# MLP waits of TensorE moved, large buffers begun at multiples of 512 bytes, and GpSimd's subtraction issued in two halves

### What does this kernel compute?

```python
def _trunk_layer(x, c, ...):
    mod = jax.nn.silu(c) @ w_ada + b_ada
    sh1, sc1, g1, sh2, sc2, g2 = jnp.split(mod[:, None, :], 6, axis=-1)
    h = _rmsnorm(x, norm1_g) * (1.0 + sc1) + sh1
    mix, new_state = _token_mixers(h, ...)        # retention, forgetting attention, differential attention
    x = x + g1 * (mix @ w_out)
    h = _rmsnorm(x, norm2_g) * (1.0 + sc2) + sh2
    x = x + g2 * (jnp.square(jax.nn.relu(h @ w_up)) @ w_down)
    return x, new_state
# D_MODEL = 1024, D_FF = 4096, DEPTH = 2
# in _token_mixers: logf = log_sigmoid(ff + b_forget), where ff = h @ (6 columns of w_in)
```

### Which lines change?

Four edits.

Two large regions of the on-chip memory begin at multiples of 512 bytes, and the stationary operand of the forget gate's product is 32 columns wide where it was 128, with smaller buffers for it. GpSimd subtracts the two halves of a unit in two instructions. TensorE's release of a chunk's last weight slot moves from the end of `down` to after the first tile of the next `up`. The wait for the last `act_lo` tiles moves, for the first three tiles of `down`, from before the first block of 128 rows (`k`) to before the last of the four.

```diff
+    place[0] = (place[0] + 511) // 512 * 512
     region_x = place[0]
...
+    place[0] = (place[0] + 511) // 512 * 512
     region_a = place[0]
...
-    wf_raw, e = at("wf_raw", [128, 176], F32, e)
-    wf_hi, e = at("wf_hi", [128, 176], F32R, e)
-    wf_lo, e = at("wf_lo", [128, 176], F32R, e)
+    wf_raw, e = at("wf_raw", [128, 80], F32, e)
+    wf_hi, e = at("wf_hi", [128, 80], F32R, e)
+    wf_lo, e = at("wf_lo", [128, 80], F32R, e)
...
-                pool.tensor_tensor(lo, raw[:, uc % 2, 0:width], hi.bitcast(F32), ALU.subtract).then_inc(w_ready, 1)
+                half = width // 2
+                pool.tensor_tensor(lo[:, 0:half], raw[:, uc % 2, 0:half], hi[:, 0:half].bitcast(F32), ALU.subtract)
+                pool.tensor_tensor(lo[:, half:width], raw[:, uc % 2, half:width], hi[:, half:width].bitcast(F32),
+                                   ALU.subtract).then_inc(w_ready, 1)
...
-                            last = mm(ps[:, 6 + g % 2, 0:GW], w[:, 6 * k:6 * k + 128],
+                            last = mm(ps[0:32, 6 + g % 2, 0:GW], w[:, 6 * k:6 * k + 32],
...
                         last.then_inc(up_ps, 1)
-                        if b and g == 0:
-
-                            pe.wait_ge(up_ps, n * 12 + b * 3)
+                        if g == 0:
+                            if b:
+                                pe.wait_ge(up_ps, n * 12 + b * 3)
+                            else:
+                                pe.wait_ge(down_ps, n * 24)
                             pe.sem_inc(w_used, 1)
...
                     if i < 3:
 
-                        pe.wait_ge(up_lo, n * 12 + (11 + g))
+                        pe.wait_ge(up_lo, n * 12 + (3 * g + 4 if first else g + 8))
                     for k in range(FB):
+                        if i < 3 and k == FB - 1:
+                            pe.wait_ge(up_lo, n * 12 + (11 + g))
...
-                pe.wait_ge(down_ps, n * 24 + 24)
-                pe.sem_inc(w_used, 1)
+                if last_one:
+                    pe.wait_ge(down_ps, n * 24 + 24)
+                    pe.sem_inc(w_used, 1)
```

More of the change, by code:

```diff
@@ L2526, in laid_out @@
     wf = i["w_in"][:, :, 7 * 384:7 * 384 + 6].reshape(L, KB, 128, 6).transpose(0, 2, 1, 3).reshape(L, 128, 48)
-    a["w_forget"] = c(np.concatenate([wf, np.zeros((L, 128, 128), np.float32)], 2))
+    a["w_forget"] = c(np.concatenate([wf, np.zeros((L, 128, 32), np.float32)], 2))
     a["b_ada"] = blocks(i["b_ada"])
```

### What does the profiler show before the change?

The page is one execution under the profiler, slowest core; times in us unless marked ns, Lnnn a source line. Parts: engine busy times, 40 slices in busy tenths (PEclk is TensorE's granted clock), DMA queues, the critical chain, the costliest instruction groups (busy, mean ns, idle before and its releaser), DMA issues.

```text
span 3440.1 us, 50000 instructions
## 1 busy us (share of the span) xinstructions
PE 3254.3 (95%) x19286; PEld 2928.3 (85%) x19286; DVE 1730.8 (50%) x3073; ACT 949.0 (28%) x1698; POOL 876.6 (25%) x478
## 2 busy tenths in 40 slices
PE   6999987899999999999999999989999999999998
PEld 3988877566789999999989888966677999999997
DVE  4745356565476555555583542146545633333335
ACT  3142111565351111111131311237534311111112
POOL 1312312121222223222322123212213132232221
PEclk8999998999999999999999999999999999999999
DMA  5513566533212222222222115663331011111112
GB/s 206 180 41 126 166 193 227 172 76 81 55 44 80 86 74 79 84 81 73 76 72 76 33 49 170 208 167 78 70 76 40 29 44 49 43 43 44 47 43 69
DMA packets 135684, 313.64 MB, mean 91 GB/s; under 512 B 52716, under 2 KB 73524, under 8 KB 132448
## 3 DMA queue, kind: packets, MB, share of 16 engines
q1 hardware_dynamic: 90848, 224.38, 22.0%
q10 hardware_dynamic: 44672, 87.03, 7.7%
HBM read 240.24 MB, written 57.90 MB: 87 GB/s over the span
## 4 chain that ended last, share of the span: by engine, by line
PE 80%; DVE 9%; ACTq 4%; DMA 3%; ACT 2%; issue 2%; SPq 1%; DVEq 0%; POOL 0%; POOLq 0%
PE ps L1359 20%; PE ps L1334 19%; PE ps L1275 9%; PE ps L998 6%; PE ps L1054 4%; PE ps L1252 4%; PE ps L1145 3%; PE ps L1188 3%; PE ps L1208 3%; PE ps L980 2%; PE ps L1022 1%; DMA crossed<-straight 1%; DVE act_lo L2372 1%; DVE tn L2002 1%; PE ps L1310 1%
## 5 line engine op out<-in xcount | busy, mean ns | idle before, releaser
L747 POOL CAST w_hi<-raw 128x1024 fp32r<-128x1024 f32 x212 | 230.8, 1089 | 2061.9 <-PEq L1365 489.6
L2187 DVE SCALAR_TENSOR_TENSOR x<-ps,mod,x 128x352 f32<-128x352 f32 (+2 forms) x768 | 353.5, 488 | 423.1 <-PE ps L1359 345.8
L750 POOL TENSOR_TENSOR w_lo<-raw,w_hi 128x1024 fp32r<-128x1024 f32 x212 | 528.1, 2491 | 36.7 <-POOL w_hi L747 36.7
L1359 PE MATMUL ps<-act_hi,w_hi 128*128 128x352 f32 x1536 | 500.9, 326 | 8.4 <-DVE act_lo L2372 8.4
L1359 PE MATMUL ps<-act_lo,w_hi 128*128 128x352 f32 x1536 | 497.9, 324 | 0.0
L1359 PE MATMUL ps<-act_hi,w_lo 128*128 128x352 f32 x1536 | 495.4, 323 | 0.0
L1334 PE MATMUL ps<-h_hi,w_hi 128*128 128x352 f32 x1344 | 434.8, 324 | 10.1 <-DVE x L2187 7.7
L1334 PE MATMUL ps<-h_lo,w_hi 128*128 128x352 f32 x1344 | 431.0, 321 | 0.0
L1334 PE MATMUL ps<-h_hi,w_lo 128*128 128x352 f32 x1344 | 431.0, 321 | 0.0
L1825 ACT ACTIVATE relu_b<-ps,consts 128x352 f32<-128x352 f32 x192 | 106.3, 554 | 1140.5 <-PE ps L1334 1121.0
L1275 PE MATMUL ps<-pT,vb 128*128 128x512 f32 (+5 forms) x1080 | 400.3, 461 | 8.8 <-ACT pT L1739 8.8
(11 more groups left out here) (220 smaller groups left out, 5974.9 us busy)
## 6 DMA issues: line engine op xcount, KB each, us to landing
raw<-in_w SPq DMA_DIRECT2D x212, 512.0 KB, 3.6
ada_next<-in_w_ada SPq DMA_DIRECT2D x48, 512.0 KB, 4.3
ada_w<-in_w_ada SPq DMA_DIRECT2D x24, 512.0 KB, 6.0
kb<-scr_k SPq DMA_DIRECT2D x36, 328.0 KB
kb<-scr_k SPq DMA_DIRECT2D x60, 164.0 KB
qb<-scr_q SPq DMA_DIRECT2D x36, 264.0 KB
ada_nat<-in_w_ada_first SPq DMA_DIRECT2D x8, 1024.0 KB, 20.6
qb<-scr_q SPq DMA_DIRECT2D x60, 132.0 KB
```

The lines of the kernel that those rows point to most:

```text
L747: pool.tensor_copy(hi, raw[:, uc % 2, 0:width]).then_inc(pool_hi, 1)
L750: pool.tensor_tensor(lo, raw[:, uc % 2, 0:width], hi.bitcast(F32), ALU.subtract).then_inc(w_ready, 1)
L1359: last = mm(ps[:, i % 6, 0:GW], w[:, k * 256 + o * 128:k * 256 + o * 128 + 128], (act_lo if low else act_hi)[:, k * T + g * GW:k * T + (g ...
L2187: last = v.scalar_tensor_tensor(xs, ps[:, bank, a - g * GW:b - g * GW], gs, xs, ALU.mult, ALU.add)
```

### What were the times without the change?

| | before |
|---|---|
| median of 3 runs | 3442.34 us (3439.36 to 3443.48) |
| the profiled execution: its own time | 3441.87 us |
| the profiled execution: span of the trace | 3440.1 us |
| TensorE matmul busy | 3254.3 us, 95% of the span |
| VectorE busy | 1730.8 us, 50% |
| ScalarE busy | 949.0 us, 28% |
| GpSimd busy | 876.6 us, 25% |
| mean DMA rate | 91 GB/s |

### What did the forecast say?

In the MLP TensorE was taken as the bound, losing time only at the seams between `up` and `down`. The terms 8.4 + 9.6 + 1 = 19 us came off 3442.3, giving 3423 us, range 3410 to 3434 us.

### What happened to the run time?

The kernel now needs 1.5% less time.

| | before | after |
|---|---|---|
| median | 3440.85 us (4 runs, 3434.1 to 3443.48) | 3389.17 us (4 runs, 3386.93 to 3391.68) |
| ratio, after to before | | 0.9853, 95% interval 0.9836 to 0.987 |
| span of the profiled execution | 3440.1 us | 3385.2 us |
| TensorE's wait for `act_lo` in `down` | 8.4 us | none left |
| pace inside `down`, start to start | 161.8 ns | 159.0 ns |

The account below looks back on a forecast made before the run.

Parts of the forecast that it names:

- For the alignment and the narrower forget gate I count nothing: The 512-byte starts of the two memory regions and the forget gate's 32-column operand were forecast to gain 0 us.
- The drain at the seam from `down` to `up`: TensorE's wait for the chunk's own last tile loses 0.94 us; 0.6 us counted back at 14 seams, 8.4 us.
- The fear that the loop's issue would keep a part: From `down` to `up`, issuing the loop's next round may still cost part of the gap, so 0.6 us counted.
- The wait for the last `act_lo` at the seam from `up` to `down`: `down`'s third tile loses 0.66 us, 16 times, 10.6 us; moved wait or halved subtraction suffices, 9.6 us counted.
- Elsewhere VectorE may gain some 1 us: Outside the seams, shorter GpSimd instructions give VectorE some 1 us, less the cost of 212 more GpSimd instructions.
- The strongest way to the slow side: Halved subtraction delays `w_lo` about 0.6 us at 48 units outside the MLP, seams keep their cost: about 3470 us.

### Why was the prediction wrong: it left out the pace inside the tiles?

The forecast was 3423 us, 19 us below before, with a range of 3410 to 3434; measured were 3389.17 us against 3440.85, a gain of 51.7 us. In the MLP, `up` and `down` are its two products; a seam is the passage from one to the other, and the pace is the mean time from start to start of two matmuls inside them. The direction and the mechanism at both seams were right. The sum missed one term altogether and had three too small. The parts of the change were also run alone; measured beside them, the kernel before took 3439.21 us, and 3439.14 beside the shift by 32 bytes.

- **"For the alignment and the narrower forget gate I count nothing": the step that failed.** No reason was given for the nothing. The buffers that `down` reads, `act_hi` and `act_lo`, began at byte 156256, 32 past a multiple of 64. Its matmuls started 161.8 ns apart, those of `up`, of the same shape, 159.2, in the same trace. With the alignment alone (and a narrower forget gate) the kernel took 3426.41 us against 3439.21, 12.8 us less, and the pace of `down` fell to 159.3. Beginning the region that holds the two buffers 32 bytes further on, with no other edit, gave 10.2 us and the same pace. At 2.8 ns for each of 4,608 matmuls the term is 13 us.
- **The drain at the seam from `down` to `up`, counted at 0.6 of 0.94 us: mechanism right, size too small.** There TensorE waited for its own last tile before it signalled a free weight slot. The fear that the loop's issue would keep a part did not come true. With the two waits moved and nothing else, the starts at all 14 seams went to 0.161 us; the term is 12.4 us where 8.4 had been counted. The trace names VectorE as what ended the gap, and it was indeed not the cause, since VectorE's work there was unchanged. Where the loop over the chunks is left, the seam had lost 0.70 us, where it is entered 0.81 to 0.82, and from one round to the next 0.92 to 0.96, so the loop's issue was probably part of the gap; it is hidden too, once TensorE may run ahead.
- **The wait for the last `act_lo` at the seam from `up` to `down`, counted at 9.6 us: near.** It was 11.0 us. VectorE makes `act_lo`, the low part of `down`'s operand, and GpSimd's subtraction held it up. That either the moved wait or the halved subtraction is enough, and that the gains don't add, was right: the moved waits alone and the halves alone each took the stall away, and with the subtraction in one piece the changed kernel still ran `down` without a stop. So these 11.0 us stand in two of the three parts measured alone, 12.8 + 18.5 + 26.8 = 58.1 us. Less one 11.0 that makes 47.1 us; the 4.6 us to the measured 51.7 are within the intervals of these runs, and no run says where they come from.
- **"Elsewhere VectorE may gain some 1 us": too small.** With the halves alone the kernel gained 18.5 us, of which the seam is 11.0; taken out of the finished change they cost 5.8 us of time (8.5 us of the traces' spans). So 6 to 8 us of the halves' gain lie outside the MLP's seams. They are in the norms, where TensorE waits for VectorE and VectorE for GpSimd. From the trace before to the one after, the waits for `rb` (a norm's sums of squares) and `h_lo` (the low part of its output) fell by 10.4 us in all, 6.1 of them between the changed kernel with the subtraction in one piece and in two. All that lies outside `up` and `down` came to 14.9 us between the two traces; the 6 us or so that the halves don't explain are not traced to a part; the four runs of the kernel before differ by 9 us among themselves.
- **The strongest way to the slow side, `w_lo` late outside the MLP, did not happen.** GpSimd's busy time grew by 75 us and TensorE's waits for `w_lo`, the low part of the weights, went from 11.6 to 11.8 us in all; with the halves alone they were 14.6.

The norm ahead of the first layer's MLP shows that fourth term. Timeline of the kernel before:

```profile
985.34 0.52 DVE L1989 TENSOR_TENSOR rb<-rb,relu_b 128x352 f32<-128x352 f32 x1
...
987.73 2.46 POOL L750 TENSOR_TENSOR w_lo<-raw,w_hi 128x1024 fp32r<-128x1024 f32 x1 [0.17 <-POOL w_hi L747]
987.85 0.57 DVE L2187 SCALAR_TENSOR_TENSOR x<-ps,mod,x 128x352 f32<-128x352 f32 x1
988.35 2.22 DVE L1989 TENSOR_TENSOR rb<-rb,relu_b 128x352 f32<-128x352 f32 x1
...
991.78 2.40 POOL L750 TENSOR_TENSOR w_lo<-raw,w_hi 128x1024 fp32r<-128x1024 f32 x1 [0.17 <-POOL w_hi L747]
...
992.40 2.16 DVE L1989 TENSOR_TENSOR rb<-rb,relu_b 128x352 f32<-128x352 f32 x1
...
994.62 0.86 PE L847 MATMUL ps<-rb,mean_of 128*128 128x352 f32 x2 [2.55 <-DVE rb L1989]
```

The same place in the kernel after:

```profile
984.28 1.36 POOL L753 TENSOR_TENSOR w_lo<-raw,w_hi 128x512 fp32r<-128x512 f32 x1 [0.17 <-POOL w_hi L749]
...
984.90 1.12 DVE L1999 TENSOR_TENSOR rb<-rb,relu_b 128x352 f32<-128x352 f32 x1
...
989.03 0.86 PE L852 MATMUL ps<-rb,mean_of 128*128 128x352 f32 x2 [0.43 <-DVE rb L1999]
```

VectorE's addition of two buffers takes 2.2 us instead of 0.5 where it meets a whole subtraction of GpSimd, and ends 0.4 us after it; beside a half it takes 1.1. TensorE waits 2.55 us for the result, and 0.43 in the kernel after. The halves do this: at the same place it waits 0.42 us with the halves alone, and 2.59 in the changed kernel with the subtraction in one piece. The update of `x`, which reads one of its two tensors from PSUM (the memory that TensorE writes to) and the other from SBUF (the main on-chip memory), runs beside the same subtraction in its usual 0.57 us. The Trainium skill (SBUF — State Buffer, Who interferes with whom) says that a VectorE instruction with two inputs in SBUF contends with a GpSimd instruction that reads SBUF, and one with at most one SBUF input does not, outside VectorE's modes that use two ports. Both kinds of row here agree: 2.22 us beside the subtraction for the first kind, 0.57 for the second.

The main cause of the measured gain is the two moved waits: 26.8 us by themselves, 23.4 of it at the two seams (12.4 + 11.0). Behind them come the start address of `down`'s operand (10.2 us with the shift by 32 bytes alone, 13 us by the pace) and, outside the seams, the halved subtraction (6 to 8 us).

### What carries over to other kernels?

Ahead of a forecast, compare the start-to-start time of equal matmuls in different stages: `down` at 161.8 beside `up` at 159.2 ns, one shape and one granted clock (1.00 in the stretches read), was a cost in plain sight, and 4,608 small differences (13 us) weigh more than 16 large gaps (11.0 us). What causes such a difference takes a run of its own. A wait of TensorE for its own last result cost 0.70 to 0.96 us a time here; where it only frees a buffer, put it behind the next tile. Where a long GpSimd instruction stretches two-input instructions of VectorE on which something waits, cut it in two, and expect the gain wherever such a wait stands, not only where you found it.

### What did the runs show of the hardware?

The start address of the moving operand (the one that is streamed through TensorE) changed the pace of 128x352 fp32r matmuls that read `act_hi` and `act_lo`. All starts inside these buffers lie multiples of 128 bytes apart, so one remainder holds for every matmul of a kernel, and the pace was:

| start of the buffer | kernel | ns a matmul in `down` |
|---|---|---|
| 32 past a multiple of 64 (96 past one of 128) | before, and with the moved waits or the halves alone | 161.8, 161.7, 161.7 |
| 64 past a multiple of 128 | the change, shifted by 64 bytes | 160.2 |
| a multiple of 128, not of 256 | before, shifted by 32 bytes | 159.3 |
| a multiple of 512 | the alignment alone; the whole change | 159.3, 159.0 |

A multiple of 128 did as well as one of 512 (159.3 each in the otherwise unchanged kernel), and `up` had 159.0 ns with the moved waits alone, where `h` still began 128 past a multiple of 512, as in the whole change, where it begins at one. What stays open is why: the output projection's matmuls (L1054 before), whose moving operands had the same remainder, gained only 1.2 ns (161.7 to 160.5, means of the start-to-start times below 0.2 us) and lost nothing when shifted by 64 bytes (160.2), so the address alone is not a full rule, and what in the reading of `act_hi` and `act_lo` makes it cost more was not tried.
